# Experts of a chunk dealt to partitions in fours; the products of tile 1 in an array of their own

## The diff under test

A chunk's 512 experts are given to the partitions four in a row: partition p holds experts 4p to 4p+3 of the chunk, where it held p, 128+p, 256+p and 384+p. So one partition's gates are one run of 4 KB in DRAM (they were four of 1 KB), its products of tiles 2 and 3 one run of 4 KB in an array of their own (four of 1 KB were read), and its products of tile 1 one run of 2 KB in another array; they were stored together in four runs of 1.5 KB. The order of the experts follows: the stationary operand of the products takes every fourth column, and a load of peer_v takes every fourth row. ScalarE's gelu is cut in two per bank, with a drain before the stores, of which there are now two.

```diff
@@ -126,7 +126,7 @@
         lo4 = nc.alloc_sbuf_tensor_at("lo4", [P, NW, 2, HALF], F32R, offset=ring_at + 4 * 4 * D)
         gslot = [ring[:, 0, :], ring[:, 1, :], rows[:, 1, :], work[:, 0:D]]
         acc0 = rows[:, 0, :]
-        p_stage = mid[:, 0:4 * TDP].rearrange("p (m t) -> p m t", m=4)
+        p_stage_1, p_stage_23 = mid[:, 0:4 * P], mid[:, 4 * P:12 * P]
 
 
         temps = work[:, D:2 * D]
@@ -260,12 +260,14 @@
         keys_d = nc.dram_tensor("keys_d", (P, TT * KT * NKEYS), F32, kind="Internal").ap()
         keys_v = keys_d.rearrange("p (t u n) -> p t u n", t=TT, u=KT)
         keys_g = keys_d.rearrange("p (g n) -> p g n", n=2 * NKEYS)
-        products = nc.dram_tensor("products", (EXPERTS * TDP, 1), F32, kind="Internal").ap()
-        products_c = products.rearrange("(c m p t) a -> c p m (t a)", m=4, p=P, t=TDP)
+        products_1 = nc.dram_tensor("products_1", (EXPERTS * P, 1), F32, kind="Internal").ap()
+        products_1c = products_1.rearrange("(c p n) a -> c p (n a)", p=P, n=4 * P)
+        products_23 = nc.dram_tensor("products_23", (EXPERTS * 2 * P, 1), F32, kind="Internal").ap()
+        products_23c = products_23.rearrange("(c p n) a -> c p (n a)", p=P, n=8 * P)
         gate_d = nc.dram_tensor("gate_d", (EXPERTS * 2 * P, 1), F32, kind="Internal").ap()
-        gate_c = gate_d.rearrange("(c m p t) a -> c p m (t a)", m=4, p=P, t=2 * P)
+        gate_c = gate_d.rearrange("(c p n) a -> c p (n a)", p=P, n=8 * P)
         gate_z = gate_d.rearrange("(c p m t) a -> c p m (t a)", m=8, p=P, t=2 * P)
-        peer_v_b = peer_v.rearrange("(b p) d -> b p d", p=P)
+        peer_v_b = peer_v.rearrange("(c p m) d -> c m p d", p=P, m=4)
         out_v = out.rearrange("b (t p) d -> (b t) p d", p=P)
 
         block = ctx.enter_context(nc.Block())
@@ -292,7 +294,8 @@
 
             def load_v(c, s):
                 sp.wait_ge(halves_done, H_V + 8 * c + 2 * (s + 1 - NW))
-                sp.dma_start(wslot[s], peer_v_b[NW * c + s]).then_inc(w_landed[s], 16)
+                sp.dma_start(wslot[s], peer_v_b[c, s] if isinstance(c, int) else
+                             peer_v_b[bass.ds(c, 1), s].rearrange("a p d -> p (a d)")).then_inc(w_landed[s], 16)
 
             def fetch_keys(m, group):
                 sp.dma_start(s_cp[m % 2], keys_g[:, bass.ds(group, 1), :].rearrange("p a n -> p (a n)")
@@ -300,7 +303,7 @@
 
             def load_ab(c, n):
                 sp.dma_start(ab_raw[n][0], gate_c[c]).then_inc(ab_landed[n], 16)
-                sp.dma_start(ab_raw[n][1], products_c[c][:, :, P:TDP]).then_inc(ab_landed[n], 16)
+                sp.dma_start(ab_raw[n][1], products_23c[c]).then_inc(ab_landed[n], 16)
 
             for s in range(NW):
                 load_u(0, s)
@@ -335,13 +338,13 @@
             for n in range(2):
                 sp.wait_ge(scattered[n], 16 * K * HEADS)
             sp.wait_ge(chosen_all, 1)
-            sp.wait_ge(p_stored, 16 * 2)
+            sp.wait_ge(p_stored, 32 * 2)
             load_ab(0, 0)
             load_v(0, 3)
             load_ab(1, 1)
             sp.dma_start(rows2, ln_rows[2:4].partition_broadcast(P)).then_inc(rows2_landed, 16)
             load_v(1, 0)
-            sp.wait_ge(p_stored, 16 * CHUNKS)
+            sp.wait_ge(p_stored, 32 * CHUNKS)
             load_ab(2, 2)
             for s in range(1, NW):
                 load_v(1, s)
@@ -516,12 +519,15 @@
 
 
                 if not isinstance(c, int) or c >= 1:
-                    act.wait_ge(p_stored, 16 * c)
+                    act.wait_ge(p_stored, 32 * c)
                 for m in range(4):
-                    act.activation(p_stage[:, m, :], bank(4 * b + m)[:, 0:TDP], ACT.Gelu_apprx_tanh
-                                   ).then_inc(p_copied, 1)
+                    act.activation(p_stage_1[:, m * P:(m + 1) * P], bank(4 * b + m)[:, 0:P], ACT.Gelu_apprx_tanh)
+                    act.activation(p_stage_23[:, 2 * m * P:2 * (m + 1) * P], bank(4 * b + m)[:, P:TDP],
+                                   ACT.Gelu_apprx_tanh).then_inc(p_copied, 1)
+                act.drain()
                 act.wait_ge(p_copied, 4 * (c + 1))
-                act.dma_start(products_c[c], p_stage).then_inc(p_stored, 16)
+                act.dma_start(products_1c[c], p_stage_1).then_inc(p_stored, 16)
+                act.dma_start(products_23c[c], p_stage_23).then_inc(p_stored, 16)
 
             def high_ab(c, n):
 
@@ -655,10 +661,10 @@
             first_tile(HEADS - 1, True)
 
             def value(j):
-                gather(act_v[:, j:j + 1], products, st_p[:, j:j + 1], val_landed)
+                gather(act_v[:, j:j + 1], products_1, st_p[:, j:j + 1], val_landed)
 
             pool.wait_ge(staged_p, 1)
-            pool.wait_ge(p_stored, 16 * CHUNKS)
+            pool.wait_ge(p_stored, 32 * CHUNKS)
             for j in range(K):
                 value(j)
 
@@ -1076,7 +1082,7 @@
                 dve.drain().then_inc(staged_r, 1)
 
             def stage_values(h):
-                dve.tensor_scalar(st_p, e1f[:, bass.ds(h * K, K)], float(TDP), col[:, 0:1], ALU.mult, ALU.add)
+                dve.tensor_scalar(st_p, e1f[:, bass.ds(h * K, K)], float(P), col[:, 0:1], ALU.mult, ALU.add)
                 dve.drain().then_inc(staged_p, 1)
 
             def u_slots(g, last=False):
@@ -1382,9 +1388,9 @@
                         for k in range(2):
                             kt = 4 * q + 2 * half + k
                             for m in range(4):
-                                at = k * COLS + m * P
-                                wh = hi4[:, (2 * q + half) % 4, at:at + P]
-                                wl = lo4[:, q, half, at:at + P]
+                                at = slice(k * COLS + m, (k + 1) * COLS, 4)
+                                wh = hi4[:, (2 * q + half) % 4, at]
+                                wl = lo4[:, q, half, at]
                                 dst = bank(4 * b + m)[:, 0:TDP]
                                 pe.matmul(dst, wh, src_high[:, kt, P:SEQ], start=(kt == 0), stop=False)
                                 pe.matmul(dst, wh, src_low[:, kt, P:SEQ], start=False, stop=False)
```

## The computation

```python
def peer(x, w_pq, sub_keys, peer_u, peer_v):
    def block(xb):                                    # 128 tokens at a time, 4 blocks
        q = (xb @ w_pq).reshape(128, 8, 2, 128)
        s1 = jnp.einsum('thd,hnd->thn', q[:, :, 0], sub_keys[:, 0])
        s2 = jnp.einsum('thd,hnd->thn', q[:, :, 1], sub_keys[:, 1])
        v1, i1 = lax.top_k(s1, 16)
        v2, i2 = lax.top_k(s2, 16)
        cand = (v1[..., :, None] + v2[..., None, :]).reshape(128, 8, 256)
        vs, ci = lax.top_k(cand, 16)
        e1 = jnp.take_along_axis(i1, ci // 16, axis=-1)
        e2 = jnp.take_along_axis(i2, ci % 16, axis=-1)
        expert = e1 * 128 + e2                        # one of 16,384
        gates = jax.nn.softmax(vs, axis=-1)
        act = jax.nn.gelu(jnp.einsum('thkd,td->thk', peer_u[expert], xb))
        return jnp.einsum('thk,thkd->td', gates * act, peer_v[expert])
    ...

def reference(...):
    for l in range(DEPTH):                            # DEPTH = 1
        q, k, v, g, xr, gr = jnp.split(h @ w_in[l], ...)
        y_ret = retention(q, k, v, g, positions)
        y_lru = rglru(xr, gr, ...)
        mix = jnp.concatenate([y_ret, y_lru], axis=-1) @ w_out[l]
        h = layer_norm(DN_ALPHA * h + mix, ln1_g[l], ln1_b[l])
        h = layer_norm(DN_ALPHA * h + peer(h, w_pq[l], sub_keys[l], peer_u[l], peer_v[l]), ln2_g[l], ln2_b[l])
```

## Where the time went without the edit

| what | value |
|---|---|
| median of 3 runs | 3308.37 us (3302.57 to 3309.13) |
| profiled execution: its own time, its span | 3307.74 us, 3305.9 us |
| granted TensorE clock, mean | 0.948 |
| TensorE busy | 2882.4 us, 87% |
| VectorE busy | 2238.4 us, 68% |
| ScalarE busy | 846.8 us, 26% |
| GpSimd busy | 1821.9 us, 55% |
| DMA | 861.49 MB in 231975 packets, mean 261 GB/s |

### Profiler output for the unedited kernel

One profiled execution on the slowest core, in us unless ns is written; L12 is line 12 of the kernel. 1 busy time (PEld: TensorE's weight loads), 2 busy tenths in 40 slices (PEclk: granted clock), 3 DMA queues, 4 the chain that ended last, 5 costly groups with the idle time before them and its releaser, 6 DMA issues.

```text
span 3305.9 us, 39137 instructions
## 1 busy us (share of the span) xinstructions
PE 2882.4 (87%) x13536; PEld 2502.0 (76%) x13536; DVE 2238.4 (68%) x2997; ACT 846.8 (26%) x996; POOL 1821.9 (55%) x1093
## 2 busy tenths in 40 slices
PE   7999989999999888787979788888849888998886
PEld 6887878787788878787878787787847677777774
DVE  5017744413504888797978788888859778888889
ACT  1013400101012323232323222332313333433332
POOL 5666645464652756657483838474757453543431
PEclk9999999999999999998999999999979899999998
DMA  5222372232235998888889798989878999999996
GB/s 199 102 91 94 109 258 81 109 133 89 86 105 196 319 319 316 292 315 284 319 268 347 244 350 279 336 289 333 294 278 343 358 361 384 396 372 371 373 378 255
DMA packets 231975, 861.49 MB, mean 261 GB/s; under 512 B 56273, under 2 KB 135249, under 8 KB 138961
## 3 DMA queue, kind: packets, MB, share of 16 engines
q0 software_dynamic: 96256, 402.90, 34.7%
q1 hardware_dynamic: 88944, 400.58, 32.2%
q10 hardware_dynamic: 46688, 57.03, 4.9%
HBM read 809.97 MB, written 50.46 MB: 260 GB/s over the span
## 4 chain that ended last, share of the span: by engine, by line
PE 34%; DVE 15%; issue 15%; POOL 13%; DMA 10%; DVEq 9%; ACTq 2%; ACT 1%; POOLq 1%; SPq 0%
POOL gate_d L619 9%; PE psum L1195 4%; PE psum L1197 4%; PE psum L1196 4%; PE psum L1416 3%; DMA ring<-peer_v 3%; PE psum L1417 3%; PE psum L1418 3%; DVE lo L1013 3%; DVE vg L1024 3%; PE psum L1215 3%; PE psum L1217 3%; PE psum L1216 3%; DMA work<-peer_u,work 2%; DMA work<-products,work 2%
## 5 line engine op out<-in xcount | busy, mean ns | idle before, releaser
L1389 PE MATMUL psum<-src_high,hi 128*128 128x384 f32 x2048 | 734.9, 359 | 215.0 <-DVE lo L1013 208.1
L508 ACT ACTIVATE hi<-ring 128x1024 fp32r<-128x1024 f32 x512 | 533.1, 1057 | 1300.5 <-PE psum L1391 898.3
L1013 DVE TENSOR_TENSOR lo<-ring,hi 128x1024 fp32r<-128x1024 f32 x512 | 620.1, 1222 | 266.9 <-ACT hi L508 235.6
L1391 PE MATMUL psum<-src_high,lo 128*128 128x384 f32 x2048 | 712.0, 348 | 0.0
L1390 PE MATMUL psum<-src_low,hi 128*128 128x384 f32 x2048 | 711.9, 348 | 0.0
L1389 PEld LDWEIGHTS psum<-src_high,hi 128*128 128x128 f32 x2048 | 405.6, 198 | 276.7 <-DVE lo L1013 217.2
L619 POOL DMA_INDIRECT gate_d<-work x256 | 560.7, 2190 | 78.0 <-issue 78.0
L1416 PE MATMUL psum<-hi,ab_high 128*128 128x512 f32 x1024 | 413.1, 403 | 124.0 <-DVE lo L1013 83.9
L592 POOL TENSOR_TENSOR w_low<-ring,w_high 128x1024 fp32r<-128x1024 f32 x160 | 400.2, 2501 | 23.5 <-issue 0.3
L1417 PE MATMUL psum<-lo,ab_high 128*128 128x512 f32 x1024 | 407.3, 398 | 0.0
L1418 PE MATMUL psum<-hi,ab_low 128*128 128x512 f32 x1024 | 406.6, 397 | 0.0
(11 more groups left out here) (201 smaller groups left out, 3858.4 us busy)
## 6 DMA issues: line engine op xcount, KB each, us to landing
ring<-u_units SPq DMA_DIRECT2D x128, 1024.0 KB, 7.1
ring<-peer_v SPq DMA_DIRECT2D x128, 1024.0 KB, 9.5
ring<-w_units SPq DMA_DIRECT2D x79, 1024.0 KB, 4.8
products<-mid ACTq DMA_DIRECT2D x32, 768.0 KB
gate_d<-big ACTq DMA_DIRECT2D x16, 1024.0 KB, 14.3
big<-gate_d SPq DMA_DIRECT2D x24, 512.0 KB, 12.7
big<-products SPq DMA_DIRECT2D x24, 512.0 KB, 14.3
vg<-x_tok ACTq DMA_DIRECT2D x4, 1024.0 KB, 8.2
```

What stands on the lines that cost most here:

```text
L508: act.activation(hi4[:, slot % 4, :], wslot[slot // 2][:, half * HALF:(half + 1) * HALF], ACT.Copy).then_inc(hi_done, 1)
L1013: dve.tensor_tensor(lo4[:, slot // 2, half, :], wslot[slot // 2][:, half * HALF:(half + 1) * HALF], hi4[:, slot % 4, :].bitcast(F32), ALU. ...
L1389: pe.matmul(dst, wh, src_high[:, kt, P:SEQ], start=(kt == 0), stop=False)
L1391: mm = pe.matmul(dst, wl, src_high[:, kt, P:SEQ], start=False, stop=(kt == KT - 1))
```

## Forecast, written ahead of the run

The last stage was taken as paced most closely by DMA transfers (0.96 busy), the stage before mostly by TensorE. Booking 22 us of gain for longer runs and 0 us for additions gave 3286 us, in 8 of 10 cases 3245 to 3335.

## Timing with the edit

Change in run time: +0.34%.

The changed kernel takes 3322.5 us (median of 20 runs, 3315.89 to 3326.73), the kernel before 3309.4 us (20 runs beside them). The ratio is 1.0034, with a 95% interval of 1.0024 to 1.0043: slower by 0.34%, about 11 us, where 3286 us was forecast. The ratio isn't the quotient of the two medians, whose difference is 13 us; for every pair of kernels in this text the two ways differ by 1 to 3 us.

The account below looks back on a forecast made before the run.

Parts of the forecast that it names:

- The failed step: Peer_u products: weight loads of 188 ns overlap the matmul before, so a strided load still hides; nothing booked.
- The forecast's bad case: Peer_u stage: strided loads hold up 6,144 matmuls by 30 ns each, 184 us; kernel near 3440 us; chance of slower 0.27.
- The gain of the longer runs: Peer_v stage: short pieces need about 40% more transfer time, 1 us per chunk, 32 us in all; 22 us booked.
- ScalarE's four activations and its drain: Peer_u stage: roughly 1 us per chunk added on an engine busy 29% of its time; 0 us on the path.
- The new stores: Stores of the products become fewer and longer, but nobody waits for them; nothing booked.
- 4 KB runs land sooner: Chunk loads: half a MB in 1 KB pieces landed in 12.7 or 14.3 us, a full MB in 8 KB rows in 9.5.
- much of a landing is queueing: Chunk loads: much of the landing time is queueing, so transfers were priced by rate, 2.8 us per MB at 375 GB/s.

## Afterwards

### Why the prediction was wrong: a strided weight load does not hide

**The main cause.** The peer_u products read their weights with a stride of four float32 elements, 16 bytes, and that makes each of 6,144 weight loads 330 ns instead of 188, and sets the matmuls 0.233 us apart instead of 0.173. The kernel before with this one thing changed took 3332.46 us against 3307.65, ratio 1.0083; the changed kernel with adjacent weights again took 3304.31 us, ratio 0.9984. So the stride costs 25 to 27 us when it alone is added to the kernel before, and 17 us (1.0034 against 0.9984) within the changed kernel, where everything else in the change gives back 5 us. Those 17 less 5 are, to rounding, the 11 us measured. The forecast had 22 us of gain: of the 33 us between the two, some 17 are the stride, booked at nothing, and some 17 a gain booked too large.

**The failed step: a strided weight load was expected still to hide, and was booked at nothing.** The forecast argued that loads overlap the matmul before, and so had room. It knew a load's length of 188 ns and the spacing of 0.17 us, which already say that a load is longer than the gap between matmuls and overlaps its neighbours; there was no row for the room that was left, and there was none for another 142 ns. The page "SBUF — State Buffer" of the Trainium skill, section "Door 1: The DMA port swizzle", tells of 16-byte cachelines and says of full bandwidth: "need ≥2 hits per line to absorb SRAM access latency". Four-byte elements 8 bytes apart give two hits per line, and 16 bytes apart one. The measured loads agree: 188 ns at 4 bytes, 194 ns at 8, 330 ns at 16. The same note gives 4 fp32 as how far one can stride for free; read as a step of four elements, that isn't so here, where this step cost 142 ns a load, and the measurement decides. That cachelines are the reason is argued from these three distances and not shown further.

**The size of the loss.** The forecast's bad case priced a hold-up of 30 ns per matmul at 184 us, most of it on the path. So the right mechanism was named there, with the wrong price. The true hold-up was twice the 30 ns, 60 ns, and cost 25 us. The 6,144 matmuls of the peer_u stage got 6,144 x 0.060 = 369 us longer, but the stage had been 1394 us long where 6,144 x 0.173 = 1063 us would do. Of the other 331 us, 208 were waits for VectorE's low parts, and at least 57 of the remaining 123 the halved clock in part of the stage (granted 0.94 over the stage; 388 of its matmuls started some 0.32 us after the one before, 0.147 us more than at full clock). The waits as the kernel before had them:

```profile
ACT hi L508 <- PE psum L1391: 898.3, 239, 12.6
...
PE psum L1389 <- DVE lo L1013: 208.1, 149, 6.4
```

The slower stream filled both: within the stage TensorE waits for nobody, and the clock is granted at 1.00. That leaves 369 - 331 = 38 us, and the stage did get 40 us longer.

**Why only 20 of the 40 us reached the next stage.** The peer_v stage can't start before the last gate is scattered and the first gates and products are read back. The chain of waits around the start of that stage in the kernel before (start us, length us, what):

```profile
2434.20 1.58 POOL gate_d L619
2436.08 3.01 DMA gate_d<-work
2439.58 12.03 DMA work<-products
...
2459.65 1.14 DVE ab_low L1033
2460.88 0.76 PE psum L1416
```

and in the changed kernel:

```profile
2405.70 1.28 ACT L549
2407.45 2.36 DVE rows L1030
...
2455.19 1.58 POOL gate_d L625
2457.07 2.97 DMA gate_d<-work
2460.47 10.69 DMA work<-products
2471.18 1.24 DVE work L1035
...
2480.44 0.77 PE psum L1422
```

GpSimd's last scatter lands at 2439.1 us before and at 2460.0 after, 21 us later. TensorE's last product moved by 40 us, from 2420 to 2460 us, but before it stood 41 us idle at that point waiting for this chain, and now 20. That the stride moves this chain is shown: the last scatter lands at 2461.2 us in the kernel before with the stride alone, and at 2435.2 us in the changed kernel with adjacent weights. By which way it does so is read from waits only. GpSimd itself does the same work; it seems held up through ScalarE and VectorE (the chain enters the last scatters from ScalarE's gelu at 2405.70 and VectorE at 2407.45 us), which follow TensorE's slower pace: ScalarE waited 1006 us for it in the stage instead of 898, VectorE 134 us for ScalarE instead of 11, and the waits of GpSimd for VectorE add up to 502 us there instead of 435.

**The gain of the longer runs was over-sized twice.** The forecast took 1 KB pieces to need 40% more transfer time than long ones, 1 us per chunk and 32 us in all, and booked 22 of them. The time of the loads' own packets is the share of their queue (q1) times the span:

```profile
q1 hardware_dynamic: 88944, 400.58, 32.2%
...
q1 hardware_dynamic: 88944, 400.58, 32.4%
...
q1 hardware_dynamic: 64368, 400.58, 32.0%
```

These are the kernel before (of 3305.9 us, 1065 us), the same with the stride alone (of 3330.6, 1079 us), and the changed kernel with adjacent weights (of 3305.4, 1058 us); the changed kernel has 31.8% of 3317.0 us, 1055 us, and the kernel before with every second column 32.5% of 3303.6, 1074 us. So kernels with the same loads differ by up to 14 us in this, and 24,576 fewer packets saved between 7 and 24 us of transfer, 0.2 to 0.8 us per chunk, and not 1. And a run with part of a load left out showed that 46 us less transfer make the kernel 21 us shorter (13 to 29), which is 0.46 (0.3 to 0.6) and not 22/32 = 0.69. Together that is 3 to 11 us at 0.46, and with the stride gone the change measured 0.16%, 5 us, with 1 to 10 us inside the interval. The page "DMA: Bandwidth & Descriptors" of the Trainium skill, section "Specifications", puts the least size for line rate at 512 bytes; pieces of 1 KB are above it, and the small gain from 4 KB agrees.

**What held.** ScalarE's four activations and its drain are not on the path: all of them are in the kernel that took 3304.31 us. The new stores are in it too, though they weren't tried by themselves. That 4 KB runs land sooner was right too (gates 12.7 to 9.1 us in that kernel, products 14.3 to 12.9). So was that much of a landing is queueing: where only a quarter of the products was loaded, 128 KB still took 12.4 us to land, against 14.3 for 512 KB.

**What stays open.** With the stride in both kernels, the rest of the change gives back more, 1.0083 against 1.0034, 0.49% or 16 us, though with an uncertainty of some 0.2%; without the stride it gives 0.16%, with 0.13% of uncertainty. The transfer times go the same way (1079 to 1055 us with the stride, 1065 or 1074 to 1058 without), but in single traces the length of the peer_v stage differs by up to 14 us between kernels that are alike in it (805 us in the changed kernel and 819 us in the same with adjacent weights; 814 us before, 816 us in both kernels with only the weights' stride changed), and whether the two gains truly differ isn't settled.

### What to carry to other kernels

When a layout change makes an engine read with a stride, look at how far apart the elements land in bytes before arguing about overlap: for TensorE's float32r weights (4 bytes each) 8 bytes cost 6 ns per load and 16 bytes 142 ns. If the operand comes from an input whose layout is free, put the permutation there; the matmuls then read adjacent columns, and the same change so made took 3304.31 us instead of 3322.5 (3307.65 and 3309.4 us for the kernel before, run beside each). And price shorter transfers by the time share of their queue and by what such a microsecond is worth in that stage, not by the time to landing.

### What the runs showed of the hardware that was not expected

A TensorE that never idled kept its full clock: in the changed kernel the granted clock was 1.00 from 1300 to 2100 us with a matmul every 0.233 us, busy 400 of 400 us, and so it was in the kernel before with the stride alone, while the kernel before, with matmuls every 0.173 us and pauses between them, was granted 0.93 there and ran part of the time at 1.2 GHz with starts 0.32 us apart. The faster stream with pauses lost clock that the slower one kept: at least 57 of the 369 us of added matmul time were made up that way. Two stretches of the kernel before, a few us apart on its timeline (start, length):

```profile
1502.09 0.52 PE L1390 MATMUL psum<-src_low,hi 128*128 128x384 f32 x1
1502.41 0.52 PE L1391 MATMUL psum<-src_high,lo 128*128 128x384 f32 x1
...
1504.67 0.33 PE L1391 MATMUL psum<-src_high,lo 128*128 128x384 f32 x1
1504.85 0.33 PE L1389 MATMUL psum<-src_high,hi 128*128 128x384 f32 x1
```

The first two matmuls start 0.32 us apart, the other two 0.18. Loads of adjacent weights at the lower clock take 0.33 us too (so the longest, of 334 ns, in the rows of the kernel before), as long as a strided one at the full clock.

A longer weight load stretched the spacing by less than its own growth: 142 ns more per load, 60 ns more per matmul, since loads overlap each other and the matmuls. Successive loads of 330 ns start 0.233 us apart (changed kernel; start, length):

```profile
1503.33 0.33 PEld L1395 LDWEIGHTS psum<-src_high,hi 128*128 128x128 f32 x1
1503.57 0.33 PEld L1396 LDWEIGHTS psum<-src_low,hi 128*128 128x128 f32 x1
```
